# Both attentions of a decoder block as one unrolled program, with fp32r projections and the overflow blocks inside the expert loop

**Trace summary.** How to read it: one execution, slowest core, us unless ns; L and a number is a source line. 1 busy time by engine, 2 the same in 40 slices (tenths; PEclk the granted TensorE clock), 3 DMA queues, 4 the chain that set the end, 5 groups by cost and what they waited for, 6 DMA issues and landing times. The chain is left out here.

```text
span 2214.0 us, 31188 instructions
## 1 busy us (share of the span) xinstructions
PE 1918.5 (87%) x9394; PEld 1442.0 (65%) x9394; DVE 1210.7 (55%) x2116; ACT 1000.1 (45%) x1441; POOL 322.6 (15%) x629
## 2 busy tenths in 40 slices
PE   1599999999988989999999999749999999999760
PEld 0367866867877677876666644437877777777540
DVE  4723422414444144556555432268888888888535
ACT  2223423424554255542221113227777777777534
POOL 0200000101111011210000001111222222222004
PEclk9999999998899999999999999859999999999875
DMA  8110110510000000135545351148999999999716
GB/s 278 29 48 20 47 28 19 190 29 11 2 10 2 1 11 2 29 76 154 151 133 151 94 214 57 47 171 326 399 399 399 399 399 399 399 399 378 284 70 237
DMA packets 236330, 358.98 MB, mean 162 GB/s; under 512 B 27201, under 2 KB 125513, under 8 KB 236113
## 3 DMA queue, kind: packets, MB, share of 16 engines
q1 hardware_dynamic: 222802, 308.18, 40.3%
q0 software_dynamic: 7200, 26.22, 3.1%
q10 hardware_dynamic: 6240, 23.60, 2.7%
HBM read 323.33 MB, written 34.64 MB: 162 GB/s over the span
## 5 line engine op out<-in xcount | busy, mean ns | idle before, releaser
L2072 DVE TENSOR_TENSOR w_lo<-room,w_hi 128x2048 fp32r<-128x2048 f32 x102 | 232.9, 2285 | 48.2 <-ACT w_hi L1970 48.2
L1970 ACT ACTIVATE w_hi<-room 128x2048 fp32r<-128x2048 f32 x102 | 194.9, 1913 | 24.3 <-DMA room<-in_w_exp_down_dram 19.7
L2072 DVE TENSOR_TENSOR w_lo<-wup,w_hi 128x2048 fp32r<-128x2048 f32 x68 | 155.5, 2292 | 55.6 <-ACT w_hi L1970 55.6
L1970 ACT ACTIVATE w_hi<-wup 128x2048 fp32r<-128x2048 f32 x68 | 129.9, 1916 | 98.2 <-DMA wup<-in_w_exp_up_dram 75.9
L1886 PE MATMUL GP<-w_hi,xT_hi 128*128 128x512 f32 x272 | 113.2, 416 | 33.2 <-DVE xT_lo L2065 33.2
L669 ACT ACTIVATE nsa_X<-nsa_X,nsa_low 128x64 f32<-128x64 f32 (+4 forms) x192 | 115.7, 602 | 52.9 <-DVE nsa_low L696 52.6
L620 PE MATMUL nsa_O<-nsa_v,nsa_PT 128*128 128x64 f32 x1056 | 135.9, 274 | 0.0
L696 DVE CUSTOM_DVE_ANT_0 nsa_X<-nsa_S,room 128x64 f32<-128x64 f32 (+4 forms) x192 | 104.5, 545 | 56.9 <-PE nsa_S L597 34.7
L620 PEld LDWEIGHTS nsa_O<-nsa_v,nsa_PT 128*128 128x128 f32 x1056 | 133.4, 198 | 2.2 <-issue 0.8
L1917 PE MATMUL YP<-w_hi,aT_hi 128*128 128x512 f32 x272 | 112.1, 412 | 17.1 <-DVE aT_lo L2083 17.1
L662 ACT ACTIVATE nsa_PT<-nsa_T 128x512 f32<-128x512 f32 (+4 forms) x200 | 82.0, 424 | 85.2 <-PE nsa_T L608 84.8
(11 more groups left out here) (352 smaller groups left out, 4217.1 us busy)
## 6 DMA issues: line engine op xcount, KB each, us to landing
wup<-in_w_exp_up_dram SPq DMA_DIRECT2D x34, 2048.0 KB, 10.6
room<-in_w_exp_down_dram SPq DMA_DIRECT2D x34, 2048.0 KB, 11.2
wgate<-in_w_exp_gate_dram SPq DMA_DIRECT2D x17, 2048.0 KB, 11.6
room<-in_w_exp_gate_dram SPq DMA_DIRECT2D x17, 2048.0 KB, 11.6
expert_rows<-mod_ffn ACTq DMA_DIRECT2D x34, 512.0 KB, 6.2
mg_wada<-in_w_ada_dram SPq DMA_DIRECT2D x32, 512.0 KB, 3.8
mix_wq<-in_w_in_dram SPq DMA_DIRECT2D x16, 512.0 KB, 3.9
expert_rows<-room SPq DMA_DIRECT2D x16, 512.0 KB, 7.8
```

The source lines that it names most:

```text
L1970: act.activation(w_hi[n][:, part], raw[:, part], ACT.Copy).then_inc(hi_done, 1)
L2072: dve.tensor_tensor(w_lo[n][:, part], raw[:, part], w_hi[n][:, part].bitcast(F32), ALU.subtract).then_inc(lo_done, 1)
```

**Old kernel.**

| | before |
|---|---|
| median of three runs | 2219.59 us |
| the profiled execution | 2215.74 us |
| its span | 2214.0 us |
| mean granted clock of TensorE | 0.944 |
| TensorE busy | 1918.5 us (87%) |
| VectorE busy | 1210.7 us (55%) |
| ScalarE busy | 1000.1 us (45%) |
| HBM traffic | 358 MB, 162 GB/s over the span |

**Computes.**

```python
mod = silu(c) @ w_ada + b_ada                     # six vectors of D
h = rmsnorm(x, g_pre_mix) * (1 + sc_m) + sh_m
q_a, kv_a, gl_a, qkv_b, f_b, mg = split(h @ w_in) # D_IN = 4896 columns
# y_a: 8 heads in 2 key groups, three causal branches, each with an ALiBi bias:
#   cmp: 63 compressed keys   o = softmax(q kc' - slope*dist) vc
#   sel: top 16 of 16 blocks of 64 keys, so all causal keys
#   win: the last 512 keys
#   y_a = g0*o_cmp + g1*o_sel + g2*o_win          # g = sigmoid(gl_a)
# y_b: 8 heads, causal, logits q k' / 8 + F_q - F_k,
#   F = cumsum(log_sigmoid(f_b + b_forget))
mixed = (sigmoid(mg_a) * (y_a @ w_o_nsa) + sigmoid(mg_b) * (y_b @ w_o_fox)) @ w_out
x = x + gt_m * rmsnorm(mixed, g_post_mix)
h2 = rmsnorm(x, g_pre_ffn) * (1 + sc_f) + sh_f
y = moe(h2)   # 32 experts in 4 groups: best group, top 2 experts in it, SwiGLU, width 512
return x + gt_f * rmsnorm(y, g_post_ffn)
```

**Change tried.**

`fox` and `nsa` become one block, `mixers`, whose program is written out unit by unit with constant waits; `Plan` lays down the order of all 22 projections and 200 units. The eight compressed units of a head (one for each tile) become one unit with eight 64-column scores side by side. The input norm writes `h_hi` and `h_lo` (fp32r) in place of `hT`, and every projection, that of the gates too, is three fp32r products for one fp32 product. Weights are split into high and low ahead; the first two items of a pair in the middle of the pair before. The values are projected last and by columns, staged in SBUF and transposed. Each pair's output is stored to DRAM, and `merge` loads both outputs again; its sigmoid gates are computed ahead of the output products, and it no longer splits `h`. The low part of the keys keeps 64 rows where it had 128. In `experts` the loop runs 34 rounds, the first two overflow blocks in it.

```diff
+            def split(i, s):
+                for b in range(2):
+                    dve.wait_ge(hi_done, i * 2 + (b + 1))
+                    dve.tensor_tensor(h_lo[:, 4 * b:4 * b + 4, bass.ds(i * P, P)],
+                                      tps[s][b][:, :].rearrange("p (k t) -> p k t", t=P),
+                                      h_hi[:, 4 * b:4 * b + 4, bass.ds(i * P, P)].bitcast(F32), ALU.subtract
+                                      ).then_inc(copied, 1)
...
+            pe.wait_ge(w_split, 2)
             for half in range(2):
+                cols = slice(half * 512, (half + 1) * 512)
                 for k in range(ND):
-                    last = pe.matmul(tl[half][:, :], w[:, k, :], hT[:, k, half * 512:(half + 1) * 512],
-                                     start=(k == 0), stop=(k == ND - 1))
+                    pe.matmul(tl[half][:, :], w_hi[:, k, :], h_hi[:, k, cols], start=(k == 0), stop=False)
+                    pe.matmul(tl[half][:, :], w_hi[:, k, :], h_lo[:, k, cols], start=False, stop=False)
+                    last = pe.matmul(tl[half][:, :], w_lo[:, k, :], h_hi[:, k, cols], start=False, stop=(k == ND - 1))
                 last.then_inc(projected, 1)
...
+class Plan:
+    def __init__(self):
+        self.items = []
+        for pair in range(8):
+            kinds = "kqv" if pair < 4 else "ckqv" if pair % 2 == 0 else "q"
+            self.items += [Item(pair, kind) for kind in kinds]
+        loads = [0, 0]
+        for j, item in enumerate(self.items):
+            item.j, item.slot = j, j % 2
+            loads[item.slot] += 16 * len(item.parts)
+            item.loads = loads[item.slot]
+        self.units = []
+        for pair in range(8):
+            for h in range(2):
+                if pair < 4:
+                    self.units += [Unit(pair, h, i, FOX) for i in TILES]
+                else:
+                    self.units.append(Unit(pair, h, 0, CMP))
+                    self.units += [Unit(pair, h, i, br) for i in TILES for br in (SEL, WIN)]
+        self.N = len(self.units)
+        for n, u in enumerate(self.units):
+            u.n = n
+            u.gated = sum(v.pair >= 4 for v in self.units[:n])
...
+    def project(item):
+        hi, lo, out = a.w.hi[item.slot], a.w.lo[item.slot], a.S[item.s % 2]
+        a.wait_for_s(pe, item.s)
+        pe.wait_ge(a.w_lo_done, item.j + 1)
+        for half in range(2):
+            cols = slice(half * 512, (half + 1) * 512)
+            for k in range(ND):
+                pe.matmul(out[:, cols], hi[:, k, :], h_hi[:, k, cols], start=(k == 0), stop=False)
+                pe.matmul(out[:, cols], hi[:, k, :], h_lo[:, k, cols], start=False, stop=False)
+                last = pe.matmul(out[:, cols], lo[:, k, :], h_hi[:, k, cols], start=False, stop=(k == ND - 1))
+            last.then_inc(a.projected, 1)
...
+    def turn_values(pair, staged):
+        for half in range(2):
+            c = plan.c_of["v", pair, half]
+            wait_for_slot(pe, a, c)
+            pe.wait_ge(a.proj[(A, V)[half]], (staged.j + 1) * PIECES)
+            for i in range(4):
+                col = (4 * half + i) * P
+                last = pe.transpose(a.T[c % 2][:, i * P:(i + 1) * P], a.stage(pair)[:, col:col + P], g.ident[:, :])
+            last.then_inc(a.turned, 1)
...
+        if u.br == CMP:
+            for i in range(NT):
+                slot = i // 4 * 4 + i % 2 * 2 + i // 2 % 2
+                cols, tile = slice(slot * HD, (slot + 1) * HD), slice(i * P, (i + 1) * P)
+                pe.matmul(out[:, cols], a.q[u.h][:, tile], a.kc_hi[:, :], start=True, stop=False)
+                last = pe.matmul(out[:, cols], a.q[u.h][LOW, tile], a.kc_lo[:, :], start=False, stop=True)
+            last.then_inc(a.scored, 1)
+            return
...
+    hook(0)
     scores(0)
+    values(0)
     scores(1)
-    for n in range(N):
-        if n + 2 < N:
+    for n in range(plan.N):
+        if plan.opens(n + 2):
+            hook(plan.units[n + 2].pair)
+            turn(n)
+            weigh(n - 1)
             scores(n + 2)
+            values(plan.units[n + 2].pair)
+        else:
+            if n + 2 < plan.N:
+                scores(n + 2)
+            turn(n)
+            for pair in plan.finishes(n):
+                turn_y(pair)
+            if n >= 1:
+                weigh(n - 1)
-        turn(n)
-        if n >= 1:
-            weigh(n - 1)
-    weigh(N - 1)
-    pe.wait_ge(a.combined, u0 + N + CR_COMB)
-    for half in range(2):
-        free_slot(C + half)
-        for i in range(4):
-            last = pe.transpose(a.T[half][:, i * P:(i + 1) * P], a.y[:, 4 * half + i, :], g.ident[:, :])
-        last.then_inc(a.turned, 1)
...
+        if u.br == CMP:
+            chain = Chain(dve, a.step, ((u.pair - 4) * 2 + u.h) * 3)
+            tiles = x.rearrange("p (i e) -> p i e", e=HD)
+            chain.link(dve.tensor_tensor(x, a.S[u.s % 2][:, 0:u.nk], a.bias_of(u), ALU.add))
+            chain.link(dve.tensor_reduce(a.c_low[:, :], tiles, AX.X, ALU.min))
+            dve.tensor_tensor(tiles, tiles, a.c_low[:, :].unsqueeze(2).to_broadcast([P, NT, HD]), ALU.subtract
+                              ).then_inc(a.read, 1)
+            return
...
+            def store_y(pair):
+                rows = (yb_dram if pair < 4 else ya_dram)[pair % 4 * P:(pair % 4 + 1) * P, :]
+                for who, half in ((A, 0), (V, 1)):
+                    wait_for_chunk(sp, a, plan.c_of["y", pair, half])
+                sp.dma_start(rows, a.yT[:, :]).then_inc(a.y_stored, 16)
...
-    LAST_DOWN = 3 * N_EXP - 1
+    N_LOOP = N_EXP + 2
+    LAST_DOWN = 3 * N_LOOP - 1
...
-                with eng.If(used > q * 4):
-                    with eng.Fori(0, 2) as half:
-                        j = q * 2 + half
-                        for s in range(2):
-                            with eng.If(used > j * 2 + s):
-                                body(j * 2 + (N_EXP + s), s, j + N_EXP // 2)
+            with eng.Fori(0, (N_OVF - 1) // 2) as j:
+                with eng.If(used > j * 2 + 2):
+                    for s in range(2):
+                        with eng.If(used > j * 2 + (2 + s)):
+                            body(j * 2 + (N_LOOP + s), s, j + N_LOOP // 2)
...
+            first, second = (sp.value_load(overflow[0:1, 1 + j:2 + j], min_val=0, max_val=N_EXP - 1) for j in range(2))
+            sp.wait_ge(lo_done, (N_EXP - 2) * 6)
+            w.load_gate(sp, d, first, 0)
             up(N_EXP - 2)
             down(N_EXP - 2)
+            sp.wait_ge(lo_done, (N_EXP - 1) * 6)
+            w.load_gate(sp, d, second, 1)
+            sp.wait_ge(lo_done, (N_EXP - 1) * 6 + 2)
+            w.load_up(sp, d, first)
             down(N_EXP - 1)
+            sp.wait_ge(lo_done, N_EXP * 6 + 2)
+            w.load_up(sp, d, second)
+            sp.wait_ge(lo_done, N_EXP * 6 + 4)
+            w.load_down(sp, d, first)
+            sp.wait_ge(lo_done, (N_EXP + 1) * 6 + 4)
+            w.load_down(sp, d, second)
```

More of the change, by code:

```diff
@@ L235, in _ @@
             act.sem_inc(squared, 1)
+            act.wait_ge(step, ND)
             for half in range(2):
@@ L353, in _ @@
         def _(sp):
-            w_mix.load_fox(sp, d, 0)
+            for part, x in ((LOW, d["cmp_w1_k"]), (HIGH, d["cmp_w1_v"])):
+                sp.dma_start(w1[part, :, part], x[0].rearrange("l d e -> d l e")).then_inc(w1_loaded, 16)
+            for item in plan.items[:2]:
+                load_item(sp, d, w_mix, item)
             sp.wait_ge(step, 9)
@@ L360, in _ @@
         def _(pool):
+            for part, other in ((LOW, HIGH), (HIGH, LOW)):
+                pool.memset(w1[part, :, other], 0.0).then_inc(w1_cleared, 1)
+            pool.wait_ge(w1_cleared, 2)
             pool.memset(valid[:, :], 1.0).then_inc(made, 1)
@@ L386, in _ @@
             last.then_inc(turned, 1)
-            pe.wait_ge(cmp_step, 3 + LEVELS)
-            pe.matmul(pec_ps[:, :], added[:, 0, :], g.ones[:, 0:1], start=True, stop=True).then_inc(cmp_step, 1)
+            pe.wait_ge(cmp_step, 2)
+            pe.wait_ge(w1_loaded, 32)
+            pe.wait_ge(w1_cleared, 2)
+            for l in range(CMP_LEN):
+                last = pe.matmul(pec_ps[:, :], w1[:, l, :], pe_cols[:, l:l + 1], start=(l == 0), stop=(l == CMP_LEN - 1))
+            last.then_inc(cmp_step, 1)
         @block.scalar
         def _(act):
+            act.wait_ge(loaded, 48)
+            act.activation(w_hi[:, :, :], w[:, :, :], ACT.Copy).then_inc(w_split, 1)
             act.wait_ge(cmp_step, 1)
@@ L407, in _ @@
         def _(dve):
[L410 to L417, removed]
+            dve.wait_ge(w_split, 1)
+            dve.tensor_tensor(w_lo[:, :, :], w[:, :, :], w_hi[:, :, :].bitcast(F32), ALU.subtract).then_inc(w_split, 1)
             dve.wait_ge(loaded, 48)
@@ L466, in load_nsa_q @@
[L466 to L487, removed]
-class Unit:
-    def __init__(self, h, i, k0, nk, br, first):
-        self.h, self.i, self.k0, self.nk, self.br, self.first = h, i, k0, nk, br, first
```

(243 more changed lines are left out.)

982 lines of the change are left out of this document (452 added, 530 removed).

**Estimate beforehand.** TensorE was taken to set the pace through both attentions, projections being the largest term. Sum: -70 - 3 - 30 - 10 - 5 - 36 + 11 + 6 = -137 us, from 2219.6 to about 2083; predicted 2080, range 2035 to 2130 us.

**Effect.** Change in run time: +10.4%.

The changed kernel takes 2450.72 us (median of four runs, 2446.17 to 2455.7) against 2221.07 us before (median of four, 2212.98 to 2227.98): a ratio of 1.1036, 95% interval 1.099 to 1.1082. The forecast was 2080 us. The profiled execution has a span of 2445.9 us and a mean granted clock of 0.83, where the kernel before had 0.944.

What follows compares the result with a forecast made beforehand.

Steps and rivals of the forecast that it cites:

- The rival in the forecast: Whole kernel: engines wait for code, or 0.8 us waits at 200 units return 160 us; about 2240 us; slower's chance 0.02.
- Projections: In the attentions, three fp32r products replace each fp32 one: 77 us less for 22 items, 70 after extra value transposes.
- compressed units: In the attentions, eight compressed units with longer VectorE chains replace 64 small ones: perhaps 10 us gained.
- Gaps: TensorE idles about 66 us in both attentions; early weight splits and next items' products half hide pair-start gaps: 30 us gained.
- Recovered clock: In the longer attention stretch, TensorE's granted clock of 0.95 may recover: another 5 us gained.
- Overflow blocks in the loop: In the experts, two overflow blocks at 36.2 us each take 18 us each inside the loop: 36 us gained.
- Input norm: At the head, splitting the normalised input adds about 11 us on VectorE, busy 20 of 21 us there.
- Gates: The gate projection, also changed to fp32r products, gives 3 us of gain.
- Reload of the outputs and splitting at a block's start: Reloading both outputs ahead of the merge and splitting weights at a block's start cost about 6 us.

**Why the prediction was wrong.**

**The main cause.** The changed kernel takes 2450.72 us in place of 2221.07 because its second score product, that with the low part of the keys, now reads 64 of the 128 partitions, between products that read all 128. Two things follow from it in the traces. TensorE runs most of the three-branch attention and parts of the other at 1.2 GHz (granted clock 0.70 on the mean of both, 0.96 before). And the weight loads of these products are no longer hidden under the product before. With only those rows put back the kernel took 2099.9 us, 0.945 of the time before; with the keys' added rows all zero 2112.51 us; with the product left out 2052.39 us; and the kernel before with only its second product halved took 2698.16 us. So the half-filled product cost 351 us, where the forecast expected a gain of 137 us from the whole change. An estimate splits the 351 us: at full clock a pair of score products takes 0.86 us in place of 0.55 with 512 columns (542.27 to 543.13 us, against 537.54 to 538.09 with full rows) and, by the median steps of the two traces, 0.45 in place of 0.22 with 64, so 352 pairs at 0.2 to 0.3 us make 70 to 110 us of loads, and the clock has the rest.

**The step that failed** is a term that the sum left at nothing: the narrowing of the keys' low part to 64 rows. It stood in the description of the change and had no line in the forecast. The forecast took its durations at the clock that the rows of before showed (0.98 and 0.95 in the attentions), and counted 5 us for a recovered clock and nothing for a lost one. The gaps did shrink (TensorE idles 8.6 us of the 1093.4 us of the changed attentions, 54.6 of 859.2 us before), and the clock fell nonetheless, to 0.70. The Trainium skill, "TensorE: Matmul & The Clock Gate", section "What's actually happening", says that the gate follows how busy TensorE has been recently. In this trace it is busy 99.94 of 100 us from 550 to 650 us by the records and stays at 0.50, so busy time by the records does not tell the clock here; that record counts a product as busy while its weight load is still running.

**The rival in the forecast was another.** It spoke of code fetched too late or a new wait in each of the 200 units, 2240 us. Neither is what happened: all idle time of TensorE in the attentions is 8.6 us.

**The other terms** are read from the kernel with the 128 rows put back, against the kernel before; by the two traces the sum is -114.7 us (2214.0 to 2099.3), where -137 was forecast. Of the missing 22 us, 13 lie in the head (20.6 us more, where 11 for the norm less 3 for the gates were forecast), 7 in the attentions (107.6 us less, where 115 was forecast), and 3 in the merge stage (9.5 us more, where 6 were forecast); the last stage took 1 us less:

- Projections: 77 us less for 22 items, with transposes of the values 70. TensorE's busy time in the attentions fell by 76.3 us (804.58 to 728.29), compressed units included, for which 10 more had been counted. The step of 0.23 us for a product of a projection held.
- Gaps: forecast 30 us, measured 31.3 (54.6 to 23.3 us of idle). The waits where a pair begins did go, as expected; the largest, four for a pair's queries, were 18.8 us before. The size is in part luck: the 66 us of idle that the forecast halved were read from 102 to 1055 us, while the attentions lie from 112 to 971 us, with the border between them at 438.5 and not at 380 us.
- Recovered clock: forecast 5 us, measured none (0.96 before, 0.95 now).
- Overflow blocks in the loop: forecast 36 us, measured 35.9 (677.52 to 641.59 us). Right in mechanism and size; the second block outside the loop took 37.5 us, from one store's copy to the next.
- Input norm: forecast 11 us, measured 8.8 in the changed kernel; the gates' block starts at 93.96 us in place of 85.15 us. Mechanism right.
- Gates: forecast 3 us of gain, measured none. The products begin with steps of 0.43 us, those of the half clock; what follows them starts 9.4 us later than before, with the block's start 8.8 us later.
- A term that was missed, in the same block: the compressed branch's constant column, before a VectorE chain and one product, is now 32 plain fp32 products of one column, at the block's end.

The timelines of that block, before and then changed:

```profile
106.65 0.42 PE L388 MATMUL pec_ps<-ones,cmp_pe_added 128*128 128x1 f32 x2
109.50 0.33 SPq L356 DMA_DIRECT2D fsum<-f_turned  x1
```

```profile
116.05 13.65 PE L414 MATMUL pec_ps<-pe_cols,cmp_w 128*128 128x1 f32 x64
118.91 0.30 SPq L373 DMA_DIRECT2D fsum<-f_turned  x1
```

They take 13.65 us against 0.42 us and now end the block, 10.8 us after the issue of the store that ended it before.

- Reload of the outputs and splitting at a block's start: forecast 6 us in all; the merge stage alone took 9.5 us more (509.85 to 519.30). TensorE waits 12 to 13 us ahead of the merge's first product, where it waited 1.7 us before, as ScalarE begins to split the merge weights only behind a small load of that block:

```profile
1232.52 0.50 SPq L1301 DMA_DIRECT2D w_o<-in_w_o_fox_dram  x1
1235.77 1.06 ACT L1406 ACTIVATE mix_hi<-mix_raw 128x1024 fp32r<-128x1024 f32 x1 [8.21 <-DMA w_o<-in_w_o_fox_dram]
...
1240.31 0.77 PE L1387 MATMUL mg_ps<-h_hi,mix_hi 128*128 128x512 f32 x1 [13.00 <-DVE mix_lo L1429]
```

Mechanism right, the term too small.

**What stays open.** The keys' and the compressed keys' second products were widened and dropped together, so their shares aren't separated; the keys' own suffice to lower the clock, as in the kernel before with that product halved the forgetting attention, which has no compressed keys, fell to 0.57 from 300 to 350 us. Why the clock falls isn't shown. The array may be idle while an unhidden weight load runs, although the record reads busy, or the unused rows themselves may count; no run has 64-row products in numbers without the alternation, which would tell the two apart. How many rows would do isn't known either.

**What to carry to other kernels.**

A product that reads fewer partitions is not a cheaper product. Alternated with full ones it took 0.43 us of TensorE in place of 0.23 us at full clock, and the clock of all its neighbours was halved in most of a stage, together worth 351 us here. After any change of operand shapes read the granted clock by stretch beside TensorE's busy time; where the engine is busy without gaps and the clock is 0.5, look for products of a new form, and try filling the rows, with zeros if need be. TensorE's busy share did not show it here; the idle time before the weight loads did (64.2 us put down to issue for the 64-row ones, 4.0 us in all with full rows).

**What the runs showed of the hardware that was not expected.**

- TensorE at 1.2 GHz for 100 us on end (550 to 650 us) while 99.94% busy.
- Rows with zeros for keys count as filled: 2112.51 us with zeros, 2099.9 us with values, 2450.72 us without the rows.
- The weight load of a 64-row product between 128-row ones starts with its product (542.70 us); with 128 rows on both sides it starts 0.23 us earlier than the product, under the one before (537.63 for 537.86 us).
- Leaving a product out gave a faster kernel with a whole clock (2052.39 us, attentions at 0.94), halving it a slower one with 0.70.
- The dense fp32r projections raise the clock again within the same stage. The window of one group of projections in the changed kernel, after some 300 us mostly at 0.50:

```profile
850.00:900.00 50.00, 50.00 (x252) 42.49 (x251) 10.77 (x19) 17.39 (x24) 0.00 (x0) 0.98 0.00 1
...
950.00:1000.00 50.00, 49.94 (x176) 39.68 (x176) 16.24 (x51) 13.55 (x30) 4.08 (x21) 0.50 0.00 0
```
